# Moving a gating unit through the sixteen attention steps of two layers, and taking its roots by Newton's method on VectorE

### Which function is being tuned?

```python
def rms_norm_2(x, gain):
    xf = x.astype(jnp.float32)
    y = xf * lax.rsqrt(jnp.mean(xf * xf, axis=-1, keepdims=True) + NORM_EPS)
    return (y * gain.astype(jnp.float32)).astype(x.dtype)

def spatial_gating(u, v, ln_g, ln_b, w_s, b_s):
    B, S, _ = u.shape
    u = jax.nn.gelu(u)
    v = layer_norm(jax.nn.gelu(v), ln_g, ln_b)
    vc = v.reshape(B, S // CHUNK_2, CHUNK_2, N_MLP_GROUPS, HEAD_DIM)
    causal = jnp.tril(jnp.ones((CHUNK_2, CHUNK_2), dtype=bool))
    ws = jnp.where(causal[None], w_s, 0)
    mixed = jnp.einsum('gts,bcsgd->bctgd', ws, vc) + b_s.T[None, None, :, :, None]
    return u * mixed.reshape(B, S, MLP_WIDTH)

def second_block(...):
...
    for i in range(DEPTH):
        a = rms_norm_2(h, pre_mix_g[i])
        z = a @ w_in[i]
        zq, zkc, zvc, zks, zvs, zkw, zvw, zg, zu, zv = jnp.split(z, split_at, axis=-1)
...
        attn = nsa_attention(q, kc, vc, k_sel, kv(zvs), k_win, kv(zvw), gates)
        mlp = spatial_gating(zu, zv, gmlp_ln_g[i], gmlp_ln_b[i], gmlp_ws[i], gmlp_bs[i])
        mix = jnp.concatenate([rms_norm_2(attn, attn_out_g[i]), rms_norm_2(mlp, mlp_out_g[i])], axis=-1) @ w_o[i]
        h = h + rms_norm_2(mix, post_mix_g[i])
        f = conv_ffn(rms_norm_2(h, pre_ffn_g[i]), w_up[i], conv_w[i], conv_b[i], w_down[i])
...
```

### Which lines change?

The plan brings the second piece of v ahead of the four compressing pieces, and both pieces of v are multiplied in steps 0 and 1; those of u in steps 6 to 9. The Gelu, norm and rows of v move from steps 9 to 12 to steps 2 to 5, the spatial product from 12 to 9, the gating itself from 13 to 10 and 11, and the turn of the gated half from 14 to 13. The output product's first piece has its second half of rows in step 14 and its first half in step 15. Two of the three roots of a layer are no longer ACT.Sqrt and a reciprocal, but an inverse root of eleven small VectorE operations: a first value from the bits and three rounds of Newton.

```diff
--- before.py
+++ after.py
@@ -351,9 +351,9 @@
     in_w, cmp_w, rest_w, out_w, conv_w, proj_w, ple_w = {}, {}, {}, {}, {}, {}, {}
     for layer in range(NL):
         in_w[layer] = W.plan([of_layer("w_in", layer, c, 9) for c in range(5)])
-        rest_w[layer] = [W.plan([of_layer("w_in", layer, 7, 9)])]
+        rest_w[layer] = [W.plan([of_layer("w_in", layer, c, 9)]) for c in (7, 8)]
         cmp_w[layer] = W.plan([of_layer("cmp_w1", layer, c, 4) for c in range(4)], split=False)
-        rest_w[layer] += [W.plan([of_layer("w_in", layer, c, 9)]) for c in (8, 5, 6)]
+        rest_w[layer] += [W.plan([of_layer("w_in", layer, c, 9)]) for c in (5, 6)]
         out_w[layer] = W.plan([of_layer("w_o", layer, c, 4) for c in (2, 3, 0, 1)])
         conv_w[layer] = W.plan([of_layer("conv_ff", layer, c, 3 * FTILES // 2) for c in range(3 * FTILES // 2)])
         proj_w[layer] = W.plan([of_layer("w_ple_proj", layer)], split=False)
@@ -2073,7 +2073,7 @@
             earlier(act, step, finish_v, p_turned, valued, turned)
             copies = [copy_rows(ZQK, c, HD ** -0.5 if c < 2 else 1.0) for c in range(3)] + [copy_rows(ZV, 0), copy_rows(ZC, 0)]
             for n in range(5):
-                W.scalar_high(min(first + n + 2, first + 5))
+                W.scalar_high(min(first + n + 2, first + 6))
                 act.wait_ge(W.used.sem, W.used_at[first + n])
                 copies[n](seen(n)).then_inc(evac.sem, evac.one())
             act.wait_ge(evac.sem, evac.at(5))
@@ -2115,6 +2115,7 @@
                 rope(ZQK[:, t, :].rearrange("p (h d) -> p h d", h=12), ROPE[:, t, :], 12).then_inc(roped.sem, roped.one())
                 vec.wait_ge(roped.sem, roped.n)
             W.vector_low(first + 5)
+            W.vector_low(first + 6)
 
         in_tensor()
         in_scalar()
@@ -2130,7 +2131,7 @@
         tots = [stat(2) for _ in range(STEPS)]
         bn, mv2, ssq, ssq_a = stat(12), stat(4), stat(2), stat(2)
         top16, tot16 = stat(TT * NH2), stat(TT * NH2)
-        variance = mv2.rearrange("p (t k) -> p t k", t=TT)[:, :, 1]
+        variance = stat(TT)
         kvc = KVC.rearrange("p (k g d) -> p k g d", k=2, g=GROUPS)
         ps, pt = [b[:, 0, :] for b in p_bufs[0]], p_bufs[1]
         flat = ZQK.rearrange("p a b -> p (a b)")
@@ -2207,7 +2208,7 @@
                 W.release(gate_w[n], last)
 
         def hidden_turn_tensor():
-            pe.wait_ge(step_a.sem, step_a.at(1))
+            pe.wait_ge(step_a.sem, step_a.at(2))
             for i in range(4):
                 last = pe.transpose(bank(4)[:, i * GROUPS * NC:(i + 1) * GROUPS * NC], HID[:, i * P:(i + 1) * P],
                                     IDENT[0:GROUPS * NC, 0:GROUPS * NC])
@@ -2259,7 +2260,7 @@
 
         def mix_tensor():
 
-            pe.wait_ge(spaced.sem, spaced.at(TT + 1))
+            pe.wait_ge(spaced.sem, spaced.at(TT))
             pe.wait_ge(evac.sem, evac.at(3))
             for g in range(8):
                 last = pe.matmul(bank(6 + g // 4)[:, g % 4 * P:(g % 4 + 1) * P].rearrange("p (t d) -> p t d", t=TT), WS[:, g, :],
@@ -2287,9 +2288,9 @@
             c, k0 = out_w[layer] + n, (4, 6, 0, 2)[n]
             wh, wl, value = W.parts(c)
             wh, wl = (x.rearrange("p (k n) -> p k n", k=2) for x in (wh, wl))
-            if t == 0:
+            if t == (n == 0):
                 pe.wait_ge(W.low_made.sem, value)
-                pe.wait_ge(hid_low.sem, hid_low.at(n + 1))
+                pe.wait_ge(hid_low.sem, hid_low.at(max(n + 1, 2)))
             cut = slice(t * P, (t + 1) * P)
             for h in range(2):
                 cols = slice(h * 512, (h + 1) * 512)
@@ -2299,7 +2300,7 @@
                 if n == 3 and (t, h) != (1, 1):
                     last.then_inc(mixed.sem, mixed.one())
                     made.append((t, h, mixed.sem, mixed.n))
-            if t:
+            if t != (n == 0):
                 W.release(c, last)
                 if n == 3:
                     made.append((1, 1, W.used.sem, W.used_at[c]))
@@ -2312,12 +2313,16 @@
                     scores_tensor(s)
                 if 1 <= s <= STEPS:
                     turn_p_tensor(s - 1)
-                if s in (0, 1, 6, 7, 8, 9, 10, 11):
-                    n = (0, 1, 6, 7, 8, 9, 10, 11).index(s)
-                    gating_tensor(n // 2, n % 2)
+                if s < 2:
+                    gating_tensor(s, 0)
+                    gating_tensor(s, 1)
+                if 6 <= s < 10:
+                    gating_tensor(2 + (s - 6) // 2, s % 2)
                 if 2 <= s < 6:
                     compress_tensor(s - 2)
-                if s == 16:
+                if s == 14:
+                    out_tensor(0, 1)
+                if s == 15:
                     pe.wait_ge(gated.sem, gated.at(4))
                     out_tensor(0, 0)
                 if s >= 2:
@@ -2330,14 +2335,12 @@
                     compressed_turn_tensor()
                 if s == 9:
                     compressed_scores_tensor()
-                if s == 11:
+                    mix_tensor()
+                if s == 12:
                     compressed_p_tensor()
-                if s == 12:
+                if s == 13:
                     compressed_values_tensor()
-                    mix_tensor()
-                if s == 14:
                     half_turn_tensor(1, 6, 2)
-            out_tensor(0, 1)
             for t in range(TT):
                 out_tensor(1, t)
             half_turn_tensor(0, 0, 4)
@@ -2365,7 +2368,7 @@
                      bank(gating_bank(n)).rearrange("p (s n) -> p s n", s=2)).then_inc(evac.sem, evac.one())
 
         def hidden_scalar():
-            act.wait_ge(spaced.sem, spaced.at(1))
+            act.wait_ge(spaced.sem, spaced.at(TT + 1))
             act.activation(HID, HID, ACT.Gelu_apprx_tanh).then_inc(step_a.sem, step_a.one())
 
         def gelu_scalar(n):
@@ -2405,35 +2408,28 @@
                     weights_scalar(s)
                 if s:
                     copy_p_scalar(s - 1)
-                if s in (2, 8, 10, 12):
-                    gating_copy_scalar((2, 8, 10, 12).index(s))
+                if s in (1, 2, 8, 10):
+                    gating_copy_scalar((1, 2, 8, 10).index(s))
+                if s in (2, 10):
+                    gelu_scalar((2, 10).index(s))
                 if s == 6:
                     hidden_scalar()
                 if s == 7:
                     hidden_copy_scalar()
-                if s in (4, 5, 7):
-                    W.scalar_high(gate_w[(4, 5, 7).index(s) + 1])
-                if s == 9:
-                    gelu_scalar(0)
-                if s == 10:
+                if s in (5, 7):
+                    W.scalar_high(gate_w[(5, 7).index(s) + 2])
+                if s == 11:
                     compressed_exp_scalar()
-                if s in (8, 10, 14):
-                    W.scalar_high(out_w[layer] + (8, 10, 14).index(s))
-                if s == 11:
-                    root_scalar(1, variance)
-                if s == 12:
+                if s in (9, 12, 14):
+                    W.scalar_high(out_w[layer] + (9, 12, 14).index(s))
+                if s == 13:
                     compressed_copy_scalar()
-                if s == 13:
-                    gelu_scalar(1)
-                if s == 14:
-                    root_scalar(2, ssq)
-                if s == 15:
                     half_high_scalar(1, 6)
                 if s == 16:
                     act.activation(idle, idle, ACT.Sqrt).then_inc(step_a.sem, step_a.one())
             act.wait_ge(finish_v.sem, finish_v.at(STEPS))
             act.activation(XN[:, 0, 0:512], MX[:, 0, 0:512], ACT.Square, accum_out=ssq_a[:, 0:1]).then_inc(squared.sem, squared.one())
-            root_scalar(3, ssq_a)
+            root_scalar(1, ssq_a)
             W.scalar_high(out_w[layer] + 3)
             half_high_scalar(0, 0)
             W.scalar_high(conv_w[layer] + 1)
@@ -2542,44 +2538,55 @@
                 vec.tensor_copy(MX[:, t, cut:512], bank(5 - t)[:, cut:512]).then_inc(gated.sem, gated.one())
             vec.wait_ge(gated.sem, gated.n)
 
+        def inverse_root_vector(x):
+
+            bits, y, z = STI[:, 8:10].bitcast(I32), STI[:, 10:12], stat(TT)
+            chained(vec.tensor_scalar(bits, x.bitcast(I32), 1, None, ALU.arith_shift_right))
+            chained(vec.tensor_scalar(y.bitcast(I32), bits, -1, 0x5f3759df, ALU.mult, ALU.add))
+            y = y.bitcast(F32)
+            for k in range(3):
+                chained(vec.scalar_tensor_tensor(z, y, -0.5, y, ALU.mult, ALU.mult))
+                chained(vec.tensor_tensor(z, z, x, ALU.mult))
+                chained(vec.scalar_tensor_tensor(y if k < 2 else x, z, 1.5, y, ALU.add, ALU.mult))
+
         def gating_norm_vector():
-            vec.wait_ge(step_a.sem, step_a.at(2))
+            vec.wait_ge(step_a.sem, step_a.at(1))
             for t in range(TT):
                 last = vec.bn_stats(bn[:, 6 * t:6 * t + 6], VV[:, t, :])
             chained(last)
```

(74 more changed lines are left out.)

### What does the profiler show before the change?

The page is one execution under the profiler, slowest core; times in us unless marked ns, Lnnn a source line. Parts: engine busy times, 40 slices in busy tenths (PEclk is TensorE's granted clock), DMA queues, the critical chain, the costliest instruction groups (busy, mean ns, idle before and its releaser), DMA issues. The chain is left out here.

```text
span 2482.7 us, 33149 instructions
## 1 busy us (share of the span) xinstructions
PE 2326.2 (94%) x13436; PEld 2028.7 (82%) x13437; DVE 1776.1 (72%) x2221; ACT 1333.1 (54%) x1457; POOL 0.2 (0%) x5
## 2 busy tenths in 40 slices
PE   5979999988999999999999999898799999979998
PEld 5868999977888888888888888687599988759997
DVE  2345556775898989898989899645488863548885
ACT  3343334544776777777777777535443343544333
POOL 0000000000000000000000000000000000000000
PEclk9989999998999999999999999889799999979999
DMA  5323554323999989898989899534045442414551
GB/s 189 147 94 114 186 188 156 122 85 145 344 366 338 379 330 380 329 379 329 378 332 378 332 373 364 228 129 153 32 164 191 174 171 95 153 39 161 187 183 73
DMA packets 78816, 551.80 MB, mean 222 GB/s; under 512 B 9834, under 2 KB 10632, under 8 KB 12484
## 3 DMA queue, kind: packets, MB, share of 16 engines
q1 hardware_dynamic: 76062, 541.32, 58.1%
q10 hardware_dynamic: 2598, 8.30, 1.0%
HBM read 548.54 MB, written 1.05 MB: 221 GB/s over the span
## 5 line engine op out<-in xcount | busy, mean ns | idle before, releaser
L131 DVE TENSOR_TENSOR weights_low<-weight_ring,weights_high 128x2048 fp32r<-128x2048 f32 x500 | 1143.2, 2290 | 312.1 <-ACT weights_high L121 301.3
L121 ACT CAST weights_high<-weight_ring 128x2048 fp32r<-128x2048 f32 x500 | 953.3, 1908 | 141.2 <-PE banks L149 128.3
L147 PE MATMUL banks<-weights_high,hidden_columns_high 128*128 128x512 f32 (+1 forms) x1560 | 574.8, 368 | 16.4 <-DVE hidden_columns L452 4.3
L149 PE MATMUL banks<-weights_high,hidden_columns_low 128*128 128x512 f32 (+1 forms) x1560 | 560.1, 359 | 0.0
L148 PE MATMUL banks<-weights_low,hidden_columns_high 128*128 128x512 f32 (+1 forms) x1560 | 559.4, 359 | 0.0
L147 PE MATMUL banks<-hidden_columns_high,weights_high 128*128 128x256 f32 x1280 | 365.8, 286 | 10.5 <-DVE statistics L564 8.6
L148 PE MATMUL banks<-hidden_columns_low,weights_high 128*128 128x256 f32 x1280 | 364.7, 285 | 0.0
L149 PE MATMUL banks<-hidden_columns_high,weights_low 128*128 128x256 f32 x1280 | 364.7, 285 | 0.0
L147 PEld LDWEIGHTS banks<-weights_high,hidden_columns_high 128*128 128x128 f32 x1560 | 305.9, 196 | 58.0 <-issue 11.0
L149 PEld LDWEIGHTS banks<-weights_high,hidden_columns_low 128*128 128x128 f32 x1560 | 304.8, 195 | 40.8
L148 PEld LDWEIGHTS banks<-weights_low,hidden_columns_high 128*128 128x128 f32 x1560 | 305.9, 196 | 36.0
(11 more groups left out here) (386 smaller groups left out, 1944.6 us busy)
## 6 DMA issues: line engine op xcount, KB each, us to landing
weight_ring<-in_moe_ff SPq DMA_DIRECT2D x336, 1024.0 KB, 5.5
weight_ring<-in_conv_ff SPq DMA_DIRECT2D x66, 1024.0 KB, 4.9
weight_ring<-in_dense_ff SPq DMA_DIRECT2D x33, 1024.0 KB, 4.8
weight_ring<-in_w_in SPq DMA_DIRECT2D x18, 1024.0 KB, 4.8
weight_ring<-in_b_w_in SPq DMA_DIRECT2D x13, 1024.0 KB, 4.8
weight_ring<-in_a_w_in SPq DMA_DIRECT2D x10, 1024.0 KB, 6.7
weight_ring<-in_cmp_w SPq DMA_DIRECT2D x8, 1024.0 KB, 4.8
weight_ring<-in_w_o SPq DMA_DIRECT2D x8, 1024.0 KB, 6.6
```

Source lines behind the costliest of these rows:

```text
L121: act.copy(self.high[:, s % PARTS, :], self.raw[:, c % RAWS, :]).then_inc(self.high_made.sem, self.high_made.one())
L131: vec.tensor_tensor(self.low[:, s % PARTS, :], self.raw[:, c % RAWS, :], f32(self.high[:, s % PARTS, :]), ALU.subtract).then_inc(self.low_ ...
L147: pe.matmul(to, lh, rh, start=first, stop=False)
L149: return pe.matmul(to, ll, rh, start=False, stop=last)
```

### What were the times without the change?

| | before |
|---|---|
| median of 3 executions | 2479.73 us (2478.67 to 2482.89) |
| profiled execution | 2484.02 us, span 2482.7 us |
| PE busy | 2326.2 us (94%) |
| DVE busy | 1776.1 us (72%) |
| ACT busy | 1333.1 us (54%) |
| PE / DVE share of the chain that ended last | 28% / 4% |
| mean granted clock | 0.961 |

### Did it help?

The kernel now needs 1.2% less time.

| | before | after |
|---|---|---|
| median | 2479.98 us (2478.67 to 2482.89, 4 runs) | 2451.02 us (2449.49 to 2452.86, 4 runs) |
| ratio to before | | 0.9881, 95% interval 0.9865 to 0.9896 |
| profiled span | 2482.7 us | 2451.0 us |
| PE / DVE / ACT busy | 2326.2 / 1776.1 / 1333.1 us | 2315.7 / 1781.3 / 1322.3 us |
| mean granted clock | 0.961 | 0.969 |

A forecast was written before the change was run, and what follows sets the result against it. TensorE's work in two layers' heads stays the same; its idle time and low clock can be won. 12 + 2.5 - 4, about 10 us a layer, 20 us in two: 2460 us, range 2447 to 2473.

The forecast's parts named there:

- The early value pieces: Steps 0 and 1, bound by TensorE's work: about 6 us more, partly given back by steps 10 and 11; net cost some 4.
- The gating's chain: Bias, product, squares, root and diagonals, spread over steps 10 and 11, off an output product's front: 12 us a layer won.
- 23 us of idle time and low clock: First layer, 1749 to 1782 us: 33 us holding about 10 us of full-clock TensorE work; 10 to 12 us expected to stay.
- four waits of 14.0 us: First layer: TensorE's waits for the heads' output products on VectorE, one of 8.1 us, said to follow the gating.
- The output product's first piece: Two output pieces' halves, instead of one, fill the low stretch and shorten the tail by 2 to 3 us a layer.
- The roots: Four root loads of 1.28 us a layer disappear; two VectorE Newton roots of roughly 2.1 us come; no term in sum.
- The adverse case: Steps 10 to 13 wait at half clock, 23 us merely moved, front's 6 us paid: about 2487 us; slower given 0.05.

### Why the forecast had the right direction and too small a size

The whole change took the kernel from 2480 to 2451 us, 29 us, where 20 us were forecast (range 2447 to 2473). The measured outcome is caused by the order of ScalarE's and VectorE's work in steps 10 to 14, not by the roots. A term at least as large as the gating's own was left out of the sum: the splits of the output product's first two weight pieces, above all that of the second, moved from step 10 to steps 12 and 13. With the old places of these splits alone put back, the finished kernel lost 15 of its 29 us.

These are the parts, each from kernels that differ by little more than it. The ratios are to the kernel before, run on the same chip; a thousandth is 2.5 us. The intervals reach 0.0014 to 0.0026 to either side, 3.5 to 6.5 us.

| part | from, to | us |
|---|---|---|
| value pieces in steps 0 and 1, norm in 3 to 5 (with Newton roots) | 1 to 1.0035 | +9 |
| splits of the output's first two pieces from 8 and 10 to 9 and 12/13 | 1.0035 to 0.9957 | -19 |
| gating from 13 to 10 and 11, its Gelu to 10, spatial product to 9, compressed branch a step later | 0.9957 to 0.9913 | -11 |
| turn from 14 to 13 | 0.9913 to 0.9907 | -1, within the intervals |
| output's first piece from 16 and the tail to 14 and 15 | 0.9907 to 0.9881 | -6 |

The sizes hold for this sequence. Put back alone into the finished kernel, the splits are worth 15 us and not 19. In the order of before they were not moved alone, so no run shows what they are worth there.

- **The early value pieces cost about 4 us a layer, net.** Forecast 4, measured 9 us in both layers. In the first layer the first three steps grew from 15.9 to 21.4 us in the finished kernel, since TensorE is bound by its own work there (busy all the time in both). With this part in place and the gating, turn, product and splits as before, the kernel was slower than before (1.0035): the second value piece's time was paid in front, and steps 10 to 13 gave back 1.2 us (25.4 to 24.1), as they had lost the product halves that had covered a wait.
- **The missing term.** VectorE can split a piece only behind ScalarE's high part of it, and the next head's output and maxima stand behind the split. In step 10 of the kernel before VectorE idled 1.0 us for this part and split for 2.3 us; half a gate piece ran on TensorE meanwhile, and its wait was 2.9 us. With those halves moved to the front, and the norm gone from VectorE, the idle time was 2.7 us and TensorE's wait 5.8 us, and 7.8 us with the gating in step 11 as well. In the new place the split starts without a wait. The first layer's traces agree on its price: steps 10 to 13 fell from 24.1 to 18.7 us when the splits were moved in the kernel with the gating in step 13, and rose from 25.1 to 30.7 us when they were put back into the finished one. The forecast did not speak of the changed step numbers of the splits. Of the two pieces that moved, neither was tried apart.
- **The gating's chain leaves step 13.** The forecast gave it 12 us a layer, out of 23 us of idle time and low clock that it saw between 1749 and 1782 us. Measured, with spatial product and turn, it is 12 us in both layers, 6 a layer. The mechanism was right: in the first layer the longest wait of TensorE fell from 8.1 to 5.1 us, and the wait of 3.9 us for the diagonals is gone. The late stretch gave what the forecast took from it: with the gating, its Gelu and the spatial product moved, the time from the scores of step 14 to the second turn fell by 12.7 us (37.1 to 24.4). But steps 10 to 13 grew by 4.4 us (18.7 to 23.1), since the chain's VectorE work of 5.4 us goes along to step 11, and step 9 took the spatial product's 2.0 us. The forecast named that VectorE work, as about 6 us, but only as a reason why half of the 23 us would stay, and not as a price beside the 12 us. Of the four waits of 14.0 us that it read behind head outputs, the one of 8.1 us stood behind the gating; that of 3.4 us in step 16 stood behind the third piece's split and the low parts of the gated half. Of the parts that moved together, the compressed branch's step and the spatial product's were not tried apart.
- **The output product's first piece.** Forecast 2 to 3 us a layer, measured 3, from intervals that overlap slightly: the piece fills two waiting steps and leaves the tail, where the stretch from the last heads' value products to the second turn fell from 9.5 to 7.0 us.
- **The roots.** The forecast named four table loads of 1.28 us a layer that go and two Newton roots of 2.1 us that come, and gave neither a term. No run shows a gain from them: Newton alone measured 1.0001 (0.9987 to 1.0015), and the new order with ScalarE's roots 0.9859 against 0.9881, with overlapping intervals. The Trainium skill, page "ScalarE: Activation LUTs", section "What ACT_TABLE_LOAD costs", gives 1283 ns for a load, and another 1380 ns of drain for each switch. The trace of the new order with ScalarE's roots agrees with the first number (1.28 us) and not with the second: the root started 0.02 us after its load, and the load 0.02 us after the exponential before it.
- **The adverse case.** The forecast's slower outcome, a front that is paid and steps 10 to 13 that are left waiting at a low clock, was put at 2487 us. Half of the change comes near it: with the value pieces in front and the gating and the splits left where they were, the kernel took 2491 us beside 2483 us for the kernel before on that chip. There the front was paid, but the 23 us were not moved to steps 10 to 13; most of them stayed where they had been. In the finished kernel steps 10 to 13 do run at a lower clock than before (0.66, where it was 0.87), and the stretch behind them at 1.00, where it was 0.66.

The size was missed in the sum's composition: one term was absent (-15 to -19 us in both layers), one was twice too large (-24 forecast, -12 measured), and the others came near. That the time fell within the range is in part luck, as these two errors have opposite signs.

### What carries over to other kernels?

Where each engine runs in program order, price every call that changes its step, also a weight split whose only visible change is a number. The long waits of TensorE here ended with a head's output on VectorE, and everything that stood ahead of that output in VectorE's order was in them. When work is moved to the front, look what it had covered: here half of the change alone made the kernel slower. Before replacing a function's table switches, look whether anything waits for them; here a root by small vector operations took 2.1 us and a square root between two loads 2.8 us, and exchanging one for the other did not change the time.

### Hardware behaviour that was not expected

A split piece took 1.9 us on ScalarE and 2.29 us on VectorE in every kernel, but with the old places of the splits the program took 7 to 10 us a layer longer. A part of that is the clock behind the wait. In the kernel with the value pieces in front and the gating and the splits in their old steps, the granted clock was 0.53 in the 13.5 us after TensorE's wait of 5.8 us. The four matmuls of the next scores took 1.65 us where they take 0.92 us at full clock, and the compressed branch's eight took 3.78 us where the kernel before had 1.99 us. Over the eight groups of matmuls up to the next scores at full clock (1734.45 to 1747.99 us) the durations add up to 5.9 us more than the same groups have at full clock. So the time after this wait cost as much again as the wait.
